# Expert rows scaled by their gates and added to x1 in DRAM by an accumulating scatter, in a hybrid encoder block with a top-4 mixture of experts

## The chip, the core and the metric

The program runs on one core of one Trainium2 chip. The metric is the device time of one execution in microseconds; the median of several runs counts. The profiler recorded one further execution, from which all rows below come. TensorE is called PE, VectorE DVE, ScalarE ACT, GpSimd POOL and SyncE SP.

## The reference

One layer works on 512 tokens of width 1024. Attention and an S5 mixer, a projection and a gated residual give x1. The change touches what follows.

```
x  = x + g1 * mix                                  # called x1 below
h2 = rms_norm(x, norm2_w) * (1 + sc2) + sh2
logits = h2 @ router_w + router_b
top_vals, top_idx = top_k(logits, 4); gates = softmax(top_vals)
each token's row of h2 goes to its 4 of 32 experts; per expert:
    z = xb @ w1 + b1                                # w1 1024 x 2048
    act = min(z_even, 7) * sigmoid(1.702 * min(z_even, 7)) * (clip(z_odd, -7, 7) + 1)
    y = act @ w2 + b2                               # w2 1024 x 1024
x  = x + g2 * sum over the 4 experts of gate * y    # g2: a vector of 1024, one for all tokens
```

All data is float32. The experts' weights are 384 MB at 12 MB for each expert, and each of them is read once.

## The kernel before, in words

Five engine programs run side by side, and semaphores order them. After attention, the S5 mixer and the projection, four tiles of 128 tokens are routed. For each tile t DVE forms x1, ACT stores it to the DRAM tensor `x1_rows` (L795) and computes the squares for the norm, DVE forms h2, PE transposes it and multiplies by the router, DVE takes the top four and the mask (L1158) and scales the gates (L1160, L1161). DVE is in order, so x1 of tile t+1 stands behind the gates of tile t. After the fourth tile DVE counts the rows of each expert and gives every (token, choice) pair a slot.

Slots come in blocks of 32, each for one expert; this input makes 80 blocks. A block takes 128 partitions, since every 1024-wide row is cut into four quarters (TILES = 4) of 256 columns (ZW), one under the other: partition 32j+r holds quarter j of row r. The block loop has a body on each engine:

- PE: up projections (8 weight pieces), a transpose of half of the activations, `rows(b + 3)` (16 matmuls of a one-hot matrix with `tok_id`, L1545, which give the row numbers of the block after next but one), the transpose of the gathered rows, down projections (4 pieces) into bank 2.
- DVE: `gated` twice (L1223 to L1228), `rows` (L1200, L1201), the gather indices (L1205), the one-hot matrix for a later block (`slots`, 128x2048), `pass_on` (L1213), the scatter indices (L1208), and the eviction of bank 2 into `y_rows_sb` (L1258).
- POOL: gather of h2 rows (L567), a copy of the scatter indices (L581) that waits until the former scatter has landed, and the scatter (L586) that waits for the eviction. The scatter writes quarter rows of 1 KB into `ys_rows`, at token*4+choice; slots of a block with no token get an index beyond the bound and write nothing.
- SP: weight pieces of 1 MB into 21 slots of SBUF (L370), each as soon as PE is done with what the slot held (`w_used`).

After the last scatter has landed, SP loads x1 (2 MB, L399) and all expert rows (8 MB, L401) into SBUF; DVE combines them for each of the four tiles by gate (L1265, L1267), multiplies by gate2 and adds x1 (L850); SP stores two halves of 64 rows for each tile (L407). Token s = 8j+i stands in row 64i+j of the work tensors, so a store goes to rows of `out` that are eight apart.

Of the kernel before, what the change touches and what calls it, by code (L numbers as in the profile page):

```python
# [25 lines left out]
BF16 = mybir.dt.bfloat16  # L26
# [6 lines left out]
P = 128  # L33
# [7 lines left out]
STEPS = 8  # L41
# [25 lines left out]
UNUSED = 4096.0  # L67
# [27 lines left out]
def program(nc, I, out):  # L95
# [8 lines left out]
    with ctx:  # L104
# [83 lines left out]
        def pack(name, shape, dt=F32):  # L188
# [24 lines left out]
        tokid = pack("tok_id", [P, NT * TOPK, 4], BF16)  # L213
# [3 lines left out]
        jc = pack("col_group", [P, 2])  # L217
        idx = pack("row_idx", [P, 4], I32)
        idf = pack("row_idx_f", [P, 2])
        warm = pack("table_warm", [P, 2])  # L220
        ones = pack("ones", [P, P])
# [13 lines left out]
        fing = at("final_rows", A, [P, 16, D])  # L235
        fx1 = at("final_x1", B, [P, NT, D])
        facc = at("final_acc", B + 16, [P, NT, D])
# [4 lines left out]
            "u_rows": [512, 512], "y_rows": [512, 512], "x1_rows": [S, D], "h2_rows": [S, D],  # L242
            "ys_rows": [S * TOPK, D]}.items()}
# [10 lines left out]
          oh_ready idx_mm idx_ready idx_next idx_out xs_loaded idx_sum scat_ready xs_tr x_ev  # L254
          w_used g_min g_sg lin_step act_ready act_tr act_ev y2_ev y2_stored
          fin_rows0 fin_g1 fin_g2 fin_g3 fin_done fin_stored""".split()
# [12 lines left out]
        ys_v = dram["ys_rows"].rearrange("s (j d) -> (s j) d", j=TILES)  # L269
# [6 lines left out]
        def _(sp):  # L276
# [105 lines left out]
            for k in range(2):  # L382
                sp.wait_ge(s[f"x1_stored{k}"], 32)
                sp.wait_ge(s[f"h2_stored{k}"], 32)
# [27 lines left out]
        def _(pool):  # L412
# [109 lines left out]
            for j in range(TILES):  # L522
                ch(pool.memset(jc[BLK * j:BLK * j + BLK, 0:1], float(j)))
                ch(pool.memset(jc[BLK * j:BLK * j + BLK, 1:2], UNUSED * TILES + j))
# [1106 lines left out]
```

## Time and the profile before

| | |
|---|---|
| median of 3 runs | 1990.88 us (1990.62 to 1990.98) |
| the profiled execution | 1993.48 us |
| its span in the trace | 1991.7 us |
| PE busy | 1613.1 us (81%) |
| DVE busy | 858.8 us (43%) |
| ACT busy | 319.7 us (16%) |
| POOL busy | 543.7 us (27%) |
| moved by DMA | 496.60 MB, mean 249 GB/s |

Busy shares are means over stages that differ: PE and DMA take turns at being the limit in the experts' stage, and neither PE nor ACT works in the last 47 us.

### The profile page before, as it was taken

To read this page: it belongs to the slowest core of one execution; us is meant where nothing else is said; L and a number is where in the kernel's file an instruction comes from. 1 tells how busy PE (TensorE), PEld (TensorE's weight loads), DVE (VectorE), ACT (ScalarE), POOL (GpSimd) and SP (SyncE) were. 2 spreads that over 40 slices of the span, in tenths; PEclk is the share of its full clock that TensorE was granted. 3 is DMA by queue.
4 is the path that set the end of the run, shared out by engine and by line. 5 is a ranking of instruction groups with operands and counts; after the bars stand their busy time and mean duration, and the time that the engine had idled before them with its cause. 6 is when DMAs were issued, how large, how long until landed. Compare 5 with 4: busy or idle time off the path is not lost.

```text
span 1991.7 us, 48483 instructions
## 1 busy us (share of the span) xinstructions
PE 1613.1 (81%) x20092; PEld 895.1 (45%) x20092; DVE 858.8 (43%) x1985; ACT 319.7 (16%) x866; POOL 543.7 (27%) x600
## 2 busy tenths in 40 slices
PE   5956999777959399997978899999999978776660
PEld 3425455445824255553534455555555534233220
DVE  3992031887453444443423344444444423222125
ACT  2005122554112111110101011111111101000000
POOL 2700006898160022222212222222222212111010
PEclk8987999998588699998989899999999989688675
DMA  8843510000437725099899986767694999999996
GB/s 267 295 171 72 99 7 1 1 1 0 128 90 273 267 77 216 21 359 408 343 409 408 408 332 241 289 258 280 269 366 175 364 408 408 408 409 408 408 375 253
DMA packets 156815, 496.60 MB, mean 249 GB/s; under 512 B 26240, under 2 KB 30412, under 8 KB 155984
## 3 DMA queue, kind: packets, MB, share of 16 engines
q1 hardware_dynamic: 144864, 470.63, 62.4%
q0 software_dynamic: 8224, 19.26, 2.8%
q10 hardware_dynamic: 3632, 5.32, 0.8%
q8 instruction: 75, 1.23, 0.3%
q14 instruction: 20, 0.16, 0.0%
HBM read 476.28 MB, written 18.87 MB: 249 GB/s over the span
## 4 chain that ended last, share of the span: by engine, by line
PE 49%; DMA 26%; DVE 10%; POOL 9%; ACT 2%; issue 2%; SPq 1%; ACTq 0%; DVEq 0%; POOLq 0%
PE bank L1565 33%; DMA w_ring<-mlp_w 23%; PE bank L1476 3%; PE bank L1366 3%; PE bank L1584 2%; PE bank L1358 1%; PE bank L1557 1%; DVE in_ops L850 1%; POOL scan_tmp L484 1%; DVE tmp L850 1%; PE bank L1545 1%; POOL state_ri L485 1%; POOL state_ri L491 1%; POOL scan_tmp L480 1%; POOL scan_tmp L483 1%
## 5 line engine op out<-in xcount | busy, mean ns | idle before, releaser
L1565 PE MATMUL bank<-w_ring,xs_T 128*32 128x256 f32 x10240 | 647.0, 405 | 86.6 <-DMA w_ring<-mlp_w 86.6
L1565 PEld LDWEIGHTS bank<-w_ring,xs_T 128*32 128x32 f32 x10240 | 334.9, 115 | 359.8 <-DMA w_ring<-mlp_w 143.9
L567 POOL DMA_INDIRECT xs<-h_rows,row_idx x82 | 189.6, 2312 | 845.2 <-DVE row_idx L1205 830.1
L1565 PE MATMUL bank<-w_ring,act_T 128*32 128x256 f32 x5120 | 330.6, 397 | 78.5 <-DMA w_ring<-mlp_w 54.6
L1223 DVE TENSOR_SCALAR glu<-bank 128x128 f32<-128x128 f32 x160 | 46.7, 292 | 605.2 <-PE bank L1565 605.2
L1565 PEld LDWEIGHTS bank<-w_ring,act_T 128*32 128x32 f32 x5120 | 153.8, 113 | 198.2 <-ACT act_T L833 54.9
L850 DVE TENSOR_TENSOR slot_onehot<-iota_slots,slots 128x2048 bf16<-128x2048 f32 x83 | 189.4, 2282 | 1.0 <-DVE slots L1186 1.0
L586 POOL DMA_INDIRECT ys_rows<-y_rows_sb,row_idx x80 | 82.4, 1030 | 218.7 <-DVE y_rows_sb L1258 216.5
L829 ACT ACTIVATE sigmoid<-glu 128x128 f32<-128x128 f32 x160 | 49.0, 306 | 571.3 <-DVE glu L1223 571.3
L833 ACT ACTIVATE act_T<-bank 128x128 f32<-128x128 f32 x160 | 44.4, 278 | 518.1 <-PE bank L1584 518.1
L1295 PE MATMUL bank<-dense_ring,c_bcast 128*128 128x512 f32 x192 | 92.5, 644 | 12.0 <-DVE modulation L850 9.9
L1366 PE MATMUL bank<-dense_ring,h_T 128*128 128x512 f32 x192 | 83.3, 593 | 0.1
L1557 PE MATMUL bank<-b_cat,expert_sel 96*32 96x256 bf16 x960 | 74.1, 292 | 0.7 <-ACT xs_T L825 0.5
L1418 PE MATMUL bank<-qk_T,q_T_masked 128*128 128x512 f32 x128 | 68.3, 661 | 5.2 <-ACT q_T_masked L720 3.2
L1476 PE MATMUL bank<-w_out,cat_T 128*128 128x512 f32 x128 | 62.7, 652 | 11.7 <-DVE cat_T L1126 10.1
L1295 PEld LDWEIGHTS bank<-dense_ring,c_bcast 128*128 128x128 f32 x192 | 39.2, 207 | 64.0 <-issue 63.6
L1258 DVE COPY y_rows_sb<-bank 128x256 f32<-128x256 f32 x80 | 34.0, 425 | 77.0 <-PE bank L1565 77.0
L1058 DVE TENSOR_REDUCE att_small<-bank 128x1 f32<-128x512 f32 x64 | 41.0, 680 | 48.8 <-PE bank L1418 48.2
L1545 PEld LDWEIGHTS bank<-tok_id,slot_onehot 128*128 128x128 bf16 x1312 | 50.6, 101 | 13.9 <-issue 9.5
L1366 PEld LDWEIGHTS bank<-dense_ring,h_T 128*128 128x128 f32 x192 | 36.2, 190 | 44.4 <-issue 44.0
L1545 PE MATMUL bank<-tok_id,slot_onehot 128*128 128x4 bf16 x1312 | 45.5, 165 | 12.3 <-DVE slot_onehot L850 12.3
L1584 PEld LDWEIGHTS bank<-ident,lin 128*128 128x128 f32 x160 | 22.6, 141 | 71.3 <-issue 71.3
(307 smaller groups left out, 1791.1 us busy)
## 6 DMA issues: line engine op xcount, KB each, us to landing
w_ring<-mlp_w SPq DMA_DIRECT2D x384, 1024.0 KB, 18.9
dense_ring<-ada_w SPq DMA_DIRECT2D x12, 2048.0 KB, 7.9
dense_ring<-w_in SPq DMA_DIRECT2D x4, 2048.0 KB, 8.1
final_rows<-ys_rows SPq DMA_DIRECT2D x4, 2048.0 KB, 19.0
w_out<-w_out SPq DMA_DIRECT2D x1, 4096.0 KB, 16.4
modulation<-ada_b SPq DMA_DIRECT2D x1, 3072.0 KB, 20.2
x_tile<-x SPq DMA_DIRECT2D x8, 256.0 KB, 4.6
toeplitz<-kpad SPq DMA_DIRECT2D x16, 128.0 KB, 5.1
```

What stands on the lines that cost most here:

```text
L567: pool.indirect_dma_start(out=xs[:], out_offset=None, in_=h2_v, in_offset=bass.IndirectOffsetOnAxis(ap=idx[:, 0:1], axis=0), bounds_check= ...
L586: pool.indirect_dma_start(out=ys_v, in_=ysb[:], in_offset=None, out_offset=bass.IndirectOffsetOnAxis(ap=idx[:, 3:4], axis=0), bounds_check ...
L829: act.activation(sg[:, q, :], glu[:, q, :], ACT.Sigmoid, scale=1.702).then_inc(s["g_sg"], 1)
L850: return dve.tensor_tensor(o, a, b_, op)
L1295: last = mm(bank[ada_bank(n)][:], cbc[:, k, :], ring[:, n % RING, k, :], start=(k == 0), stop=(k == KT - 1))
L1366: last = mm(bk[:], hT[:, k, t * P:(t + 1) * P], ring[:, c % RING, k, :], start=(k == 0), stop=(k == KT - 1))
L1418: mm(bank[2 * (n % 2) + c][:], qm[:, t % 2, g % 4, g // 4, :], qkT[:, 1, g // 4, :], start=True, stop=True).then_inc(s["sc_mm"], 1)
L1476: last = mm(bank[2 * (t % 2) + k][:], catT[:, c, t * P:(t + 1) * P], wout[:, c, 512 * k:512 * k + 512], start=(c == 0), stop=(c == KT - 1))
L1545: last = mm(bank[6][:, 0:4], ohs[:, q, :], tokid[:, q, :], start=(q == 0), stop=(q == NT * TOPK - 1))
L1557: mm(bk[BLK * j:BLK * j + BLK, 0:ZW], selE[:, e, :], bcat[:, first + ZW * j:first + ZW * j + ZW], start=True, stop=False)
L1565: last = mm(bk[BLK * j:BLK * j + BLK, 0:ZW], x(h0 + i), w[:, i, ZW * j:ZW * j + ZW], start=False, stop=(stop and i == 1))
L1584: last = tr(bank[4 + q][:, h * P:(h + 1) * P], lin[:, q, h * P:(h + 1) * P], ident[:])
```

## The change

The gates no longer wait in SBUF for the end. They travel with the row numbers: `tok_id` has six columns in place of four, three for the row number (with a one for "slot is used") and three for the gate, split into three bf16 parts whose sum is the gate in float32. The splitting is five small DVE operations for each tile in the router loop. `rows` sums the three gate columns into `gate_queue`, `next_gate` shifts that queue by one at the head of each block, and the eviction multiplies by the gate (a scalar for each partition) and by `gate2_quarters`, gate2 cut into quarters, which POOL copies once. The scatter gets `compute_op=ALU.add` and goes to `x1_rows`, which has 32 more rows: unused slots add zeros there, each to a row of its own, so every scatter writes 128 quarter rows. ACT fills these 32 rows with one more store. At the end SP copies `x1_rows` to `out` from DRAM to DRAM in four transfers.

The core of the diff:

```diff
-        tokid = pack("tok_id", [P, NT * TOPK, 4], BF16)
+        tokid = pack("tok_id", [P, NT * TOPK, 6], BF16)
...
             sp.wait_ge(s["y2_stored"], n_blocks * 16 + 16)
-            sp.dma_start(fx1[:], dram["x1_rows"].rearrange("(t p) n -> p t n", p=P)).then_inc(s["fin_rows0"], 16)
-            for t in range(NT):
-                sp.dma_start(fing[:, TOPK * t:TOPK * t + TOPK, :].rearrange("p k d -> p (k d)"),
-                             dram["ys_rows"][t * P * TOPK:(t + 1) * P * TOPK, :]
-                             .rearrange("(p k) d -> p (k d)", k=TOPK)).then_inc(s[f"fin_g{t}" if t else "fin_rows0"], 16)
-            for t in range(NT):
-                sp.wait_ge(s["fin_done"], t + 1)
-                for k in range(2):
-                    sp.dma_start(ov[2 * t + k], facc[64 * k:64 * k + 64, t, :]).then_inc(s["fin_stored"], 16)
-            sp.wait_ge(s["fin_stored"], 32 * NT)
+            sum_rows = dram["x1_rows"][0:S, :].rearrange("(i j) d -> i j d", i=STEPS)
+            for h in range(4):
+                sp.dma_start(ov[2 * h:2 * h + 2], sum_rows[2 * h:2 * h + 2]).then_inc(s["fin_stored"], 16)
+            sp.wait_ge(s["fin_stored"], 16 * 4)
...
             for j in range(TILES):
+                ch(pool.tensor_copy(g2q[BLK * j:BLK * j + BLK, :], mod[BLK * j:BLK * j + BLK, 5, ZW * j:ZW * j + ZW]))
...
-                pool.indirect_dma_start(out=ys_v, in_=ysb[:], in_offset=None,
+                pool.indirect_dma_start(out=sum_v, in_=ysb[:], in_offset=None,
                                         out_offset=bass.IndirectOffsetOnAxis(ap=idx[:, 3:4], axis=0),
-                                        bounds_check=last_row, oob_is_err=False).then_inc(s["y2_stored"], 16)
+                                        bounds_check=last_row, oob_is_err=True, compute_op=ALU.add).then_inc(s["y2_stored"], 16)
...
                 act.dma_start(dram["x1_rows"][t * P:(t + 1) * P, :], x1[:, t % 2, :]).then_inc(s[f"x1_stored{t % 2}"], 16)
+                if t == NT - 1:
+                    act.dma_start(dram["x1_rows"][S:S + BLK, :], x1[0:BLK, t % 2, :]).then_inc(s[f"x1_stored{t % 2}"], 16)
...
                 ch(dve.tensor_scalar(gat[:, t, :], gat[:, t, :], gs[:, 1:2], None, ALU.mult))
+                g3 = tokid[:, TOPK * t:TOPK * t + TOPK, 3:6]
+                ch(dve.tensor_copy(g3[:, :, 0], gat[:, t, :]))
+                ch(tt(gr[:, 0, :], gat[:, t, :], g3[:, :, 0], ALU.subtract))
+                ch(dve.tensor_copy(g3[:, :, 1], gr[:, 0, :]))
+                ch(tt(gr[:, 1, :], gr[:, 0, :], g3[:, :, 1], ALU.subtract))
+                dve.tensor_copy(g3[:, :, 2], gr[:, 1, :]).then_inc(s["gate_cols"], 1)
...
                 dve.tensor_reduce(idf[:, 0:1], bank[6][:, 0:2], AX.X, ALU.add).then_inc(s["idx_sum"], 1)
-                dve.tensor_reduce(idf[:, 1:2], bank[6][:, 0:4], AX.X, ALU.add).then_inc(s["idx_sum"], 1)
-                dve.wait_ge(s["idx_sum"], v * 2)
+                dve.wait_ge(s["idx_sum"], v * 3 - 2)
+                dve.scalar_tensor_tensor(idf[:, 1:2], bank[6][:, 2:3], jc[:, 2:3], idf[:, 0:1], ALU.mult, ALU.add).then_inc(s["idx_sum"], 1)
+                dve.wait_ge(s["gate_next"], v * 2)
+                dve.tensor_reduce(gq[:, 2:3], bank[6][:, 3:6], AX.X, ALU.add).then_inc(s["idx_sum"], 1)
+                dve.wait_ge(s["idx_sum"], v * 3)
+
+            def next_gate(v):
+
+                dve.tensor_copy(gq[:, 0:1], gq[:, 1:2]).then_inc(s["gate_next"], 1)
+                dve.wait_ge(s["gate_next"], v * 2 - 1)
+                dve.tensor_copy(gq[:, 1:2], gq[:, 2:3]).then_inc(s["gate_next"], 1)
...
             with dve.Fori(0, n_blocks) as b:
+                dve.wait_ge(s["y2_ev"], b + 1)
+                next_gate(b + 3)
                 gated(0, b)
...
                 dve.wait_ge(s["w_used"], b * CPE + CPE)
-                dve.tensor_copy(ysb[:], bank[2][:, 0:ZW]).then_inc(s["y2_ev"], 1)
-
-            dve.wait_ge(s["fin_rows0"], 32)
-            for t in range(NT):
-                if t:
-                    dve.wait_ge(s[f"fin_g{t}"], 16)
-                o = facc[:, t]
-                ch(dve.tensor_scalar(o, fing[:, TOPK * t], gat[:, t, 0:1], None, ALU.mult))
-                for k in range(1, TOPK):
-                    ch(dve.scalar_tensor_tensor(o, fing[:, TOPK * t + k], gat[:, t, k:k + 1], o, ALU.mult, ALU.add))
-                ch(tt(o, o, mod[:, 5], ALU.mult))
-                tt(o, o, fx1[:, t], ALU.add).then_inc(s["fin_done"], 1)
+                dve.scalar_tensor_tensor(ysb[:], bank[2][:, 0:ZW], gq[:, 0:1], g2q[:], ALU.mult, ALU.mult).then_inc(s["y2_ev"], 1)
```

Three places of the program, as the engines get it. SP's queue at the end of the program, before: the last weight pieces, then ten loads and stores (the counts stand behind the shapes).

```order
L394 REGISTER_ALU
L370 DMA w_ring_81<-mlp_w 128x2x1024
L397 TENSOR_LOAD block_ends
L397 ISA x2
L398 ISA
L399 DMA final_x_182<-x_rows 128x4x1024
L401 DMA final_rows<-ys_rows 128x4096 x4
L407 DMA out<-final_acc 64x1024 x8
```

The same place of the changed kernel. `x_rows` is the work tensor in DRAM, and both sides of the four copies are in DRAM.

```order
L392 REGISTER_ALU
L368 DMA w_ring_81<-mlp_w 128x2x1024
L395 TENSOR_LOAD block_ends
L395 ISA x2
L396 ISA
L399 DMA out<-x_rows 2x64x1024 x4
```

The loads and stores with 128 or 64 steps in their first dimension are gone; four copies of 512 KB have 2 steps in it, then 64 rows of 1024.

DVE's queue in the router loop, from the mask of the third tile to x1 of the fourth, before:

```order
L1158 TENSOR_REDUCE mask<-onehot_155 128x32
L1160 RECIPROCAL gate_sum<-gate_sum 128x1
L1161 TENSOR_SCALAR gates<-gates,gate_sum 128x4
L850 TENSOR_TENSOR x_tile<-bank,modulation 128x512 x2
L850 TENSOR_TENSOR x_tile<-x_tile,x_again 128x1024
```

And in the changed kernel:

```order
L1157 TENSOR_REDUCE mask<-onehot_155 128x32
L1159 RECIPROCAL gate_sum<-gate_sum 128x1
L1160 TENSOR_SCALAR gates<-gates,gate_sum 128x4
L1162 CAST tok_id<-gates 128x4
L849 TENSOR_TENSOR gate_rest<-gates,tok_id 128x4
L1164 CAST tok_id<-gate_rest 128x4
L849 TENSOR_TENSOR gate_rest<-gate_rest,tok_id 128x4
L1166 CAST tok_id<-gate_rest 128x4
L849 TENSOR_TENSOR x_tile<-bank,modulation 128x512 x2
L849 TENSOR_TENSOR x_tile<-x_tile,x_again 128x1024
```

Five operations that depend on each other now stand between the gates and the next tile's x1.

DVE's queue in the block loop, from the sums of the row numbers to the eviction, before:

```order
L1200 TENSOR_REDUCE row_idx_f<-bank 128x1
L1201 TENSOR_REDUCE row_idx_f<-bank 128x1
L1202 REGISTER_ALU
L1250 ISA
L1205 TENSOR_SCALAR row_idx<-row_idx_f,col_group 128x1
L850 TENSOR_TENSOR slot_onehot<-iota_slots,slots 128x2048
L1195 REGISTER_ALU
L1196 TENSOR_SCALAR iota_slots<-iota_slots 128x128
L1254 REGISTER_ALU
L1212 REGISTER_ALU
L1213 COPY row_idx<-row_idx 128x1
L1208 TENSOR_SCALAR row_idx<-row_idx_f,col_group 128x1
```

And in the changed kernel (the eviction behind it is the L1277 of the diff's last line, and two copies of `next_gate` stand at the loop's head):

```order
L1205 TENSOR_REDUCE row_idx_f<-bank 128x1
L1206 ISA
L1207 SCALAR_TENSOR_TENSOR row_idx_f<-bank,col_group,row_idx_f 128x1
L1209 TENSOR_REDUCE gate_queue<-bank 128x1
L1269 ISA
L1219 TENSOR_SCALAR row_idx<-row_idx_f,col_group 128x1
L849 TENSOR_TENSOR slot_onehot<-iota_slots,slots 128x2048
L1200 REGISTER_ALU
L1201 TENSOR_SCALAR iota_slots<-iota_slots 128x128
L1226 REGISTER_ALU
L1227 COPY row_idx<-row_idx 128x1
L1222 TENSOR_SCALAR row_idx<-row_idx_f,col_group 128x1
```

The second sum has become two dependent operations, and the gather indices come one operation later.

## Rows read from the trace of the kernel before

**Rows 1.** The page's chain that ended last: shares of the span by engine.

```profile
PE 49%; DMA 26%; DVE 10%; POOL 9%; ACT 2%; issue 2%; SPq 1%; ACTq 0%; DVEq 0%; POOLq 0%
```

**Rows 2.** Scatters (POOL, x = count) by stretch: length, busy, PEclk, DMA share, GB/s.

```profile
697.00:875.00 178.00, 13.41 (x13) 0.99 0.36 139
875.00:1150.00 275.00, 17.51 (x17) 0.90 0.99 395
1150.00:1592.00 442.00, 35.02 (x34) 0.99 0.73 285
1592.00:1945.00 353.00, 16.48 (x16) 0.78 1.00 400
```

**Rows 3.** Two stretches: length, PE, weight loads, DVE, ACT, POOL busy, PEclk, DMA, GB/s.

```profile
875.00:1150.00 275.00, 228.95 (x3712) 121.24 (x3708) 92.39 (x262) 26.73 (x97) 57.97 (x49) 0.90 0.99 395
1150.00:1592.00 442.00, 424.30 (x7736) 247.13 (x7728) 197.40 (x556) 57.47 (x209) 122.26 (x104) 0.99 0.73 285
```

**Rows 4.** Scatters in windows of 25 us, one with two, one with none.

```profile
1675.00:1700.00 25.00, 2.06 (x2) 1.00 1.03 407
...
1825.00:1850.00 25.00, 0.00 (x0) 0.64 1.03 408
```

**Rows 5.** Timeline of the end: start, duration, engine, line, count, [idle before].

```profile
1943.77 1.03 POOL L586 DMA_INDIRECT ys_rows<-y_rows_sb,row_idx  x1 [6.20 <-DVE y_rows_sb L1258]
1946.12 0.37 SPq L399 DMA_DIRECT2D final_x<-x_rows  x1
1946.52 2.12 SPq L401 DMA_DIRECT2D final_rows<-ys_rows  x4
1958.98 0.75 DVE L1265 TENSOR_SCALAR final_acc<-final_rows,gates 128x1024 f32<-128x1024 f32 x1 [16.06 <-DMA final_rows<-ys_rows]
...
1987.67 1.10 SPq L407 DMA_DIRECT2D out<-final_acc  x2
```

**Rows 6.** DMA: POOL's queue (packets, MB, share); issues (count, KB, us to landing).

```profile
q0 software_dynamic: 8224, 19.26, 2.8%
...
out<-final_acc SPq DMA_DIRECT2D x8, 256.0 KB, 3.1
```

**Rows 7.** The scatter's line alone, its last row.

```profile
DMA to landing us min/median/max: 2.3/5.8/7.3
```

**Rows 8.** Timeline of the router loop's last tile and of the first block's indices.

```profile
658.62 0.23 DVE L1161 TENSOR_SCALAR gates<-gates,gate_sum 128x4 f32<-128x4 f32 x1
658.89 1.29 DVE L850 TENSOR_TENSOR x_tile<-bank,modulation 128x512 f32<-128x512 f32 x2
...
661.47 0.33 ACTq L795 DMA_DIRECT2D x_rows<-x_tile  x1
...
676.34 0.23 DVE L1161 TENSOR_SCALAR gates<-gates,gate_sum 128x4 f32<-128x4 f32 x1
...
676.98 0.69 DVE L850 TENSOR_TENSOR count_cmp<-bank,thresholds 128x512 f32<-128x512 f32 x1 [0.41 <-PE bank L1535]
...
686.87 0.16 DVE L1200 TENSOR_REDUCE row_idx_f<-bank 128x1 f32<-128x2 f32 x1 [0.49 <-PE bank L1545]
...
687.14 0.21 DVE L1205 TENSOR_SCALAR row_idx<-row_idx_f,col_group 128x1 int32<-128x1 f32 x1
```

**Rows 9.** Timeline of one block where PE never waits, and the next one's start.

```profile
712.93 1.05 POOL L586 DMA_INDIRECT ys_rows<-y_rows_sb,row_idx  x1 [1.76 <-DVE y_rows_sb L1258]
...
723.54 0.20 POOL L581 COPY row_idx<-row_idx 128x1 int32<-128x1 int32 x1
...
724.20 0.43 DVE L1258 COPY y_rows_sb<-bank 128x256 f32<-128x256 f32 x1
...
725.48 1.03 POOL L586 DMA_INDIRECT ys_rows<-y_rows_sb,row_idx  x1 [1.74 <-DVE y_rows_sb L1258]
...
727.76 0.29 DVE L1223 TENSOR_SCALAR glu<-bank 128x128 f32<-128x128 f32 x1 [3.14 <-PE bank L1565]
...
732.11 0.29 PE L1557 MATMUL bank<-b_cat,expert_sel 96*32 96x256 bf16 x4
```

More of the change, by code:

```diff
@@ L216, in program @@
         pm = pack("part_mod", [P, 4])
-        jc = pack("col_group", [P, 2])
+        jc = pack("col_group", [P, 3])
         idx = pack("row_idx", [P, 4], I32)
@@ L220, in program @@
         warm = pack("table_warm", [P, 2])
+        gq = pack("gate_queue", [P, 4])
+        gr = pack("gate_rest", [P, 2, TOPK])
         ones = pack("ones", [P, P])
@@ L253, in program @@
           r_mm lg_ready g_exp mask_ready pos_mm blocks_ready consts2 bias_src bias_ready sel_ready d_ready
-          oh_ready idx_mm idx_ready idx_next idx_out xs_loaded idx_sum scat_ready xs_tr x_ev
+          oh_ready idx_mm idx_ready idx_next idx_out xs_loaded idx_sum gate_cols gate_next scat_ready xs_tr x_ev
           w_used g_min g_sg lin_step act_ready act_tr act_ev y2_ev y2_stored
-          fin_rows0 fin_g1 fin_g2 fin_g3 fin_done fin_stored""".split()
+          fin_stored""".split()
         s = {n: sem(n) for n in names}
@@ L382, in _ @@
             for k in range(2):
[L383 removed]
+                sp.wait_ge(s[f"x1_stored{k}"], 32 + 16 * k)
                 sp.wait_ge(s[f"h2_stored{k}"], 32)
@@ L530, in _ @@
                 ch(pool.iota(pm[32 * q:32 * q + 32, 0:1], pattern=[[1, 1]], base=0, channel_multiplier=1, allow_small_or_imprecise_dtypes=True))
-            for col, pat, mult in ((0, [[0, NT], [0, TOPK]], 4), (1, [[TOPK * P, NT], [0, TOPK]], 0),
-                                   (2, [[0, NT], [1, TOPK]], 0)):
+            for col, pat, mult in ((0, [[0, NT], [0, TOPK]], TILES), (1, [[TILES * P, NT], [0, TOPK]], 0)):
                 ch(pool.iota(tokid[:, :, col].rearrange("p (t k) -> p t k", k=TOPK), pattern=pat, base=0,
                              channel_multiplier=mult, allow_small_or_imprecise_dtypes=True))
-            ch(pool.memset(tokid[:, :, 3:4], -UNUSED))
+            ch(pool.memset(tokid[:, :, 2:3], 1.0))
             ch.sync()
@@ L558, in _ @@
             pool.wait_ge(s["h2_stored1"], 32)
+            for k in range(2):
+                pool.wait_ge(s[f"x1_stored{k}"], 32 + 16 * k)
             pool.wait_ge(s["blocks_ready"], 2)
             n_blocks = pool.value_load(nbi[0:1, E - 1:E], min_val=1, max_val=MAXB)
-            last_token, last_row = pool.to_reg(S * TILES - 1), pool.to_reg(S * TOPK * TILES - 1)
+            last_token, last_row = pool.to_reg(S * TILES - 1), pool.to_reg((S + BLK) * TILES - 1)
             def gather(first):
@@ L1200, in rows @@
                 dve.tensor_reduce(idf[:, 0:1], bank[6][:, 0:2], AX.X, ALU.add).then_inc(s["idx_sum"], 1)
-                dve.tensor_reduce(idf[:, 1:2], bank[6][:, 0:4], AX.X, ALU.add).then_inc(s["idx_sum"], 1)
-                dve.wait_ge(s["idx_sum"], v * 2)
+                dve.wait_ge(s["idx_sum"], v * 3 - 2)
[7 more added lines that the diff above has]
+                dve.tensor_copy(gq[:, 1:2], gq[:, 2:3]).then_inc(s["gate_next"], 1)
             def gather_rows():
-                dve.tensor_scalar(idx[:, 0:1], idf[:, 0:1], TILES / TOPK, jc[:, 0:1], ALU.mult, ALU.add).then_inc(s["idx_ready"], 1)
+                dve.tensor_scalar(idx[:, 0:1], idf[:, 0:1], jc[:, 0:1], None, ALU.add).then_inc(s["idx_ready"], 1)
             def scatter_rows(v):
-                dve.tensor_scalar(idx[:, 1:2], idf[:, 1:2], float(TILES), jc[:, 1:2], ALU.mult, ALU.add).then_inc(s["idx_next"], 1)
+                dve.tensor_scalar(idx[:, 1:2], idf[:, 1:2], jc[:, 1:2], None, ALU.add).then_inc(s["idx_next"], 1)
             def pass_on(v):
@@ L1232, in _ @@
             slots(1)
+            ch(dve.memset(gq[:], 0.0))
+            next_gate(1)
             rows(1)
+            next_gate(2)
             gather_rows()
@@ L1540, in _ @@
             pe.wait_ge(s["sel_ready"], 1)
+            pe.wait_ge(s["gate_cols"], NT)
             def rows(v):
@@ L1544, in rows @@
                 for q in range(NT * TOPK):
-                    last = mm(bank[6][:, 0:4], ohs[:, q, :], tokid[:, q, :], start=(q == 0), stop=(q == NT * TOPK - 1))
+                    last = mm(bank[6][:, 0:6], ohs[:, q, :], tokid[:, q, :], start=(q == 0), stop=(q == NT * TOPK - 1))
                 last.then_inc(s["idx_mm"], 1)
```

15 lines of the change are left out of this document (7 added, 8 removed).

## The prediction

> **What bounds the kernel now.** I read the chain that ended last first: PE has 49% of the span and DMA 26% [rows 1], so neither alone is the limit. Then I cut the experts' stage into four stretches, with the scatters in each [rows 2]. From 697 to 875 us the DMA share is 0.36, and from 1150 to 1592 PE works 424 of 442 us [rows 3]: there PE sets the pace. From 1592 to 1945 the share is 1.00 at 400 GB/s: the weights set it. Between them, 875 to 1150, both nearly do: share 0.99, PE busy 229 of 275 us. Last I read the timeline of the end [rows 5]: scatter issued at 1943.77, loads from 1946.12, first combining operation at 1958.98, last two stores from 1987.67, end of the span at 1991.7. These 47.9 us after the last scatter's issue are serial, and the change works on them.
>
> **What it removes.** All of that but the scatter: 12.8 us of loading (1958.98 - 1946.12) and 28.7 us of combining (1987.67 - 1958.98), then the last stores. Nothing covers it.
>
> **What stands there instead.** The last scatter, 2.35 us from issue to SP's next step before (1946.12 - 1943.77), reads 128 KB more; at the 408 GB/s of a full window [rows 4] that is 0.3 us, so 2.7. Then four DRAM-to-DRAM copies of 512 KB. A store of 256 KB lands 3.1 us after its issue [rows 6]; 0.64 us of that is data at 408 GB/s, so 2.4 us are fixed. The issues of later copies lie under the data of the first. The open price is the data time of 2 MB. No row shows such a copy. The rates are bounded by rows: 408 GB/s on all 16 DMA engines is 25.5 GB/s for each, and the 4 MB that the first combining operation waited for took 12.8 us, 20.5 GB/s for each. The number of engines is bounded too: 16 at best (2.1 MB / 408 GB/s = 5.1 us). At worst the first dimension of the transfer decides how it is shared. Every load, store and gather of the kernel before has 16 or more steps there; the new copies have 2 on their `out` side. With two engines, the same two for all four copies, 2.1 MB / 51 GB/s = 41.1 us (51 us at the slower rate). I take two engines at 25.5 GB/s: the instruction carries nothing else by which to split, and the rows below 16 steps that would refute it don't exist. The end is then 2.7 + 2.4 + 41.1 + 0.4 (from the last store's landing, 1988.2 + 3.1, to the end of the span) = 46.6 us, against 47.9: **1.3 us saved**, not forty.
>
> The Trainium skill, page "DMA: Bandwidth & Descriptors", section "Why a DMA increments its semaphore by 16 and not by 1", states such a rule: the largest k up to 16 that divides the slowest dimension of both sides is the number of engines, and on the hardware path they are the lowest-numbered k. No run here shows it yet. By that rule k is 2 here and the copies share one pair. The Trainium skill's page "Collectives: The Full Stack", section "The bandwidth ceiling: the fold count and why AG ≠ RS ≠ AR", gives 31 GB/s for an engine in that setting; an estimate from it is 34 us for the copies and 8 us saved.
>
> **The router loop and the first block.** These add to a serial path. In the third tile x1 of the fourth follows the gates directly: L1161 at 658.62, x1 at 658.89 [rows 8]. One small dependent operation costs some 0.2 us there (0.27 from one start to the next here), so five are 1.0 us. In the first two tiles PE is in the projection's matmuls meanwhile; they cost nothing. ACT issues one more store before the squares: its sibling takes 0.33 us, +0.35. In the fourth tile the five end 1.0 us later, of which 0.41 us were idle before L850 at 676.98: +0.6. In the first block, sum to gather indices took 0.27 us (686.87 to 687.14); now it is three dependent operations and two copies of `next_gate`, 0.9 us, so +0.6. Together **+2.5 us**. The first block's weights are there and DMA rests (share 0.36 in [rows 2]), so the start of the experts' stage shifts and all behind it, 1 to 1. POOL's four copies of gate2 lie in its wait for the bias rows, and would cost about a microsecond if that cover were gone.
>
> **In the block, where PE sets the pace.** From one scatter to the next are 12.55 us (712.93, 725.48) [rows 9]. `next_gate` stands at the head of DVE's body, where DVE idles 3.14 us before L1223. `rows` takes some 0.35 us more; the one-hot matrix, index copy and eviction move back by that, the eviction from 724.20 to about 724.6, and PE asks for bank 2 at 732.11. The eviction itself (0.43 us for a copy) could double and stay under that. The matmuls of `rows` have two more columns, and their weight load sets their pace. What waits for a longer scatter: POOL's index copy at 723.54, then DVE's index copy and eviction, then the next scatter, 1.94 us after that copy starts. So a landing of up to 12.55 - 1.94 = 10.6 us costs nothing; now it is 5.8 us in the median and 7.3 at most [rows 7]. **0 us.**
>
> **In the block, where DMA sets the pace.** A window with two scatters moves 407 GB/s, one with none 408 [rows 4]: a scatter's bytes push weights aside. POOL's queue moved 19.26 MB [rows 6], 10.75 of it the 82 gathers of 131 KB; so a scatter wrote 0.105 MB. Now each writes 0.131 MB, and an addition must also read 0.131 MB of destination. If the engines' reading side is the limit, it has 0.262 MB instead of 0.105: 0.157 MB / 408 GB/s = 0.385 us for each scatter. If reading the destination is free, 0.06 us. I take the upper price, since the share of all 16 engines is 1.00, for all 16 scatters of the last stretch (6.2 us) and for half of the 17 from 875 to 1150 (3.3 us), where PE has half the say: **+9.5 us**. Bounds: 33 x 0.06 = 2 and 33 x 0.385 = 13. An addition that holds its engine longer than its bytes would be above that.
>
> The Trainium skill says in that same section of "Collectives: The Full Stack" that an add in the DMA path needs two source reads and that this, and not the arithmetic, halves its rate. No row here tests it; by it the price would be the upper one taken.
>
> **Sum.** -1.3 + 2.5 + 9.5 = +10.7 us. The profiled execution (1993.48) becomes 2004.2. It lies 2.6 us above the median of the runs, so the median should be 1990.88 + 10.7 = **2001.6 us**.
>
> **Rivals.**
> - *The copies run on all engines* (faster; 0.17). The end is 2.7 + 2.4 + 5.1 + 0.4 = 10.6 us, 37.3 saved, -25.3 in all: 1965.6 us. For it: everything else in the trace runs at the full rate. Against: nothing else has an outermost dimension of 2. The sum is even where the copies take 41.1 - 10.7 = 30.4 us, so from three engines (27.4 us) upward the change wins, and at four (20.6 us) by 10 us.
> - *The addition is nearly free and the pair quick* (0.2). Two engines, 2 us for the scatters: -1.3 + 2.5 + 2 = +3.2, 1994.1 us; a pair some 15% quicker than 25.5 GB/s each would take 6 more off: 1988.
> - *The addition is slow enough to lead the block* (slower; 0.1). Past 10.6 us to landing, each further microsecond stands in the 34 blocks from 1150 to 1592: at 12 us, 34 x 1.4 = 48 us, 2049 us. For it: nothing overlaps one scatter with the next. Against: a landing of 7.3 us would have to grow by 45% with 0.4 us of added bytes.
> - *The forecast's case* (0.53): 1994 to 2015, with the slower pair (51 us) at its upper end.
>
> **Range and chances.** 1987 to 2025 takes in the forecast's case and the cheap addition and part of the slow one, and leaves out the copies on all engines. I take 0.2% (4 us) as about what a measurement of this kernel can tell from no change. Faster than 1986.9: 0.17 for the first rival and 0.03 from the quick pair, 0.20. Within 4 us: most of the second, 0.17. Slower: 0.63.
>
> **What would show it.** Between the last scatter's landing and the end: four copies in SP's queue, about 43 us at some 50 GB/s with a DMA share near 0.13 if two engines work; 8 us at a share near 1 if all do. Landing of the scatters: medians of 6 to 7 us are the forecast, above 10 the slow rival. The last stretch's start and all before it back to the first block should come 2.5 us later, plus what the second stretch adds. The distance of scatters in the second stretch should stay 12.55 us. From 1592 on the same work should take 6 us longer. The forecast is wrong if the copies are shared by more than three engines, or if the scatters' landing passes 10.6 us.

## The result, and the profile after

| | before | after |
|---|---|---|
| median | 1990.75 us (1988.52 to 1990.98, 4 runs) | 2004.89 us (2003.03 to 2006.99, 4 runs) |
| ratio | | 1.0068, 95% interval 1.0053 to 1.0083 |
| profiled execution, span | 1993.48, 1991.7 us | 2006.99, 2005.2 us |
| last scatter issued | 1943.77 us | 1958.48 us |
| from there to the end of the span | 47.9 us | 46.7 us |

The change is 14 us slower. The spans differ by 13.5 us, and the last two lines split them: everything up to the last scatter's issue costs 14.7 us more, and the end gives 1.2 us back. The ratios in this text leave out one execution of e4_four (2652.25 us) and one of e7_best (1992.54 us), in which the granted clock was lower (0.552 and 0.849, against 0.885 and 0.889).

The end first. The timeline of the changed kernel (start, duration, engine, line, count):

```profile
1957.13 0.48 DVE L1277 SCALAR_TENSOR_TENSOR y_rows_sb<-bank,gate_queue,gate_quarters 128x256 f32<-128x256 f32 x1 [4.08 <-PE bank L1575]
1958.48 1.60 POOL L583 DMA_INDIRECT x_rows<-y_rows_sb,row_idx  x1 [5.95 <-DVE y_rows_sb L1277]
1962.19 19.32 SPq L399 DMA_DIRECT2D out<-x_rows  x4
```

A window inside the copies, with nothing else at work (length, busy and count of PE, weight loads, DVE, ACT, POOL, then PEclk, DMA share, GB/s):

```profile
1965.00:2000.00 35.00, 0.00 (x0) 0.00 (x0) 0.00 (x0) 0.00 (x0) 0.00 (x0) 0.50 0.13 52
```

The DMA share is 0.13, two engines of sixteen, at 52 GB/s for the pair. The scatter takes 3.7 us to SP's next step instead of 2.35 [rows 5], then the copies take 43.0 us to the end of the span.

The scatters of the changed kernel by stretch. The borders are moved by 2.5 to 5 us, so that each stretch holds as many scatters as its sibling in [rows 2], but for the last scatter:

```profile
697.00:877.50 180.50, 20.83 (x13) 0.98 0.41 140
877.50:1155.00 277.50, 27.17 (x17) 0.88 1.01 389
1155.00:1597.00 442.00, 54.30 (x34) 0.99 0.77 285
1597.00:1958.00 361.00, 23.95 (x15) 0.78 1.02 397
```

I set the borders, so the lengths measure nothing; where the time is lost is read from the table of shifts below. The PE-paced stretch has 34 scatters at a DMA share of 0.77 (0.73 before), and the last one has 397 GB/s. POOL needs 1.60 us for each scatter (54.30 / 34) and needed 1.03. POOL's queue has more packets (packets, MB, share of 16 engines' span), to be read against [rows 6]:

```profile
q0 software_dynamic: 15904, 21.35, 5.3%
HBM read 467.89 MB, written 19.01 MB: 243 GB/s over the span
```

That is 7680 packets more, 96 for each of 80 scatters. The 2.1 MB more are the zeros of the unused slots; the page's bytes do not count the read of the destination.

The router loop's third tile and the first block, for [rows 8] (timeline):

```profile
659.72 0.23 DVE L1160 TENSOR_SCALAR gates<-gates,gate_sum 128x4 f32<-128x4 f32 x1
659.98 0.18 DVE L1162 CAST tok_id<-gates 128x4 bf16<-128x4 f32 x1
...
660.80 0.17 DVE L1166 CAST tok_id<-gate_rest 128x4 bf16<-128x4 f32 x1
660.90 1.29 DVE L849 TENSOR_TENSOR x_tile<-bank,modulation 128x512 f32<-128x512 f32 x2
...
663.84 0.45 ACTq L794 DMA_DIRECT2D x_rows<-x_tile  x1
...
689.89 0.16 DVE L1205 TENSOR_REDUCE row_idx_f<-bank 128x1 f32<-128x2 f32 x1
...
690.66 0.20 DVE L1219 TENSOR_SCALAR row_idx<-row_idx_f,col_group 128x1 int32<-128x1 f32 x1
...
691.77 2.46 POOL L564 DMA_INDIRECT xs<-h_rows,row_idx  x1 [98.53 <-DVE row_idx L1219]
...
696.13 0.69 PE L1561 MATMUL bank<-ident,xs 128*128 128x128 f32 x2 [2.30 <-DMA xs<-h_rows,row_idx]
```

The same gather of the kernel before and the transpose that waits for it:

```profile
688.26 2.45 POOL L567 DMA_INDIRECT xs<-h_rows,row_idx  x1 [96.02 <-DVE row_idx L1205]
...
694.93 0.69 PE L1551 MATMUL bank<-ident,xs 128*128 128x128 f32 x2 [4.62 <-DMA xs<-h_rows,row_idx]
```

The gather is issued 3.5 us later, but its transpose starts only 1.2 us later: 4.4 us after the issue instead of 6.7. The reason is what else is landing. Windows at the gather, of the kernel before (three) and the changed one (two):

```profile
690.00:692.00 2.00, 0.31 (x12) 0.22 (x9) 0.23 (x2) 0.00 (x0) 1.31 (x2) 0.50 1.04 414
692.00:694.00 2.00, 0.00 (x0) 0.00 (x0) 0.00 (x0) 0.00 (x0) 0.00 (x0) 0.50 0.71 278
694.00:696.00 2.00, 0.69 (x2) 0.29 (x2) 0.99 (x4) 0.35 (x1) 0.00 (x0) 0.50 0.01 5
```

```profile
692.00:694.00 2.00, 0.59 (x16) 0.50 (x16) 1.41 (x2) 0.00 (x0) 2.00 (x1) 0.50 0.98 393
694.00:696.00 2.00, 0.00 (x0) 0.00 (x0) 0.44 (x3) 0.00 (x0) 0.83 (x2) 0.50 0.43 139
```

All 16 engines are busy with weights when the gather is issued. By the trace's records of single packets, the last weight packet ends at 694.1 us before and at 695.2 us in the changed kernel, and the transpose starts 0.8 and 0.9 us behind it. In all thirteen traces of this text that distance is 0.8 to 1.2 us, whereas the gather's issue lies 4.3 to 6.7 us ahead of the transpose. The burst of weights sets the start of the first block, and the later gather is covered by it.

Last, two blocks where PE sets the pace, for [rows 9]:

```profile
714.42 1.65 POOL L583 DMA_INDIRECT x_rows<-y_rows_sb,row_idx  x1 [1.81 <-DVE y_rows_sb L1277]
...
722.65 2.34 POOL L564 DMA_INDIRECT xs<-h_rows,row_idx  x1 [6.58 <-DVE row_idx L1219]
725.00 0.20 POOL L578 COPY row_idx<-row_idx 128x1 int32<-128x1 int32 x1
...
725.64 0.48 DVE L1277 SCALAR_TENSOR_TENSOR y_rows_sb<-bank,gate_queue,gate_quarters 128x256 f32<-128x256 f32 x1
726.99 1.61 POOL L583 DMA_INDIRECT x_rows<-y_rows_sb,row_idx  x1 [1.79 <-DVE y_rows_sb L1277]
```

The distance is 12.57 us (12.55 before). The index copy that must wait for the scatter's landing starts as soon as the gather's issue is over (722.65 + 2.34 = 724.99), so the landing is under 10.6 us and leads nothing. The page prints no landing for the adding scatter, but the trace has the events of its semaphore: from issue to the last of them are 7.8 us in the median and 9.0 at most over 80 scatters, with 15 or all of its 16 events recorded (in the kernel before the same reading gives the 5.8 and 7.3 of [rows 7]).

**Where the time goes, scatter by scatter.** The table lists the start of scatter number b, less the start of the same scatter in the kernel before. "Growth" is the last column less the first. All runs below are in it, since it separates the experts' stage from what happens ahead of it, which differs by up to 4 us between kernels that are the same there (b=0 from -2.3 to +1.7). Each row is one trace against one trace, and the one of the kernel before (1993.48 us) is 2.6 us above its median.

```
kernel              b=0    b=15    b=36    b=64    b=79   growth   to the end
after              +1.5    +1.5    +8.9    +8.9   +14.7    13.2      46.7
e1_plain           -1.7    -1.7    -2.3    -2.3    -1.4     0.3      45.5
e2_rows64          -0.3    -0.4    +6.8    +6.8   +13.1    13.5      13.5
e11_64again        -2.3    -2.2    +4.6    +4.7   +10.7    13.0      13.8
e4_four            -1.7    -1.7    +5.5    +5.6   +11.1    12.8      27.1
e6_eight           +1.7    +1.7    +8.8    +8.9   +13.8    12.1      16.9
e3_skip            +1.0    +1.0    +5.8    +5.8    +8.8     7.8      46.7
e9_64skip          -2.0    -2.0    +2.2    +2.3    +5.5     7.5      13.1
e10_64plain        -0.1    -0.1    +3.4    +3.5    +4.1     4.2      12.5
e8_before_add      -1.0    -1.0    +2.1    +2.1    +5.2     6.2      49.1
e5_twice           +1.3    +7.3   +17.0   +29.0   +34.5    33.2      46.8
e7_best            +0.4    +0.4    +3.4    +3.4    +6.5     6.0      14.0
```

In the changed kernel the shift is flat up to block 15, grows by 7.4 us up to block 36, is flat to block 64 and grows by 5.8 us to the last: 21 and 15 scatters, 0.37 us for each of the 36 on average, all of them where the weights' DMA sets the pace for most of the time.

### The profile page after: what moved, and what is told of

The parts are those of the page before. It is cut to its first block, busy times and chain, and to the rows that moved or that the text cites. A ratio compares the mean times of both kernels' runs of the same rounds, so it can differ in the third digit from the quotient of the medians.

```text
span 2005.2 us, 48724 instructions
## 1 busy us (share of the span) xinstructions
PE 1620.8 (81%) x20092; PEld 897.5 (45%) x20092; DVE 878.6 (44%) x2228; ACT 319.8 (16%) x866; POOL 592.6 (30%) x607
## 3 DMA queue, kind: packets, MB, share of 16 engines
q0 software_dynamic: 15904, 21.35, 5.3%
HBM read 467.89 MB, written 19.01 MB: 243 GB/s over the span
## 4 chain that ended last, share of the span: by engine, by line
PE 48%; DMA 25%; DVE 9%; POOL 9%; issue 3%; ACT 3%; SPq 1%; ACTq 0%; DVEq 0%; POOLq 0%
PE bank L1575 32%; DMA w_ring<-mlp_w 23%; PE bank L1484 3%; PE bank L1374 3%; PE bank L1594 1%; PE bank L1366 1%; DVE in_ops L849 1%; PE bank L1567 1%; POOL scan_tmp L476 1%; DVE tmp L849 1%; PE bank L1555 1%; POOL state_ri L477 1%; POOL state_ri L483 1%; POOL scan_tmp L472 1%; POOL scan_tmp L475 1%
## 5 line engine op out<-in xcount | busy, mean ns | idle before, releaser
L1237 DVE TENSOR_SCALAR glu<-bank 128x128 f32<-128x128 f32 x160 | 46.7, 292 | 571.4 <-PE bank L1575 571.4
L583 POOL DMA_INDIRECT x_rows<-y_rows_sb,row_idx x80 | 127.8, 1598 | 216.2 <-DVE y_rows_sb L1277 200.4
L1277 DVE SCALAR_TENSOR_TENSOR y_rows_sb<-bank,gate_queue,gate_quarters 128x256 f32<-128x256 f32 x80 | 38.1, 477 | 70.8 <-PE bank L1575 70.8
L1555 PE MATMUL bank<-tok_id,slot_onehot 128*128 128x6 bf16 x1312 | 45.6, 166 | 13.3 <-DVE slot_onehot L849 13.3
```

The source lines that it names most:

```text
L583: pool.indirect_dma_start(out=sum_v, in_=ysb[:], in_offset=None, out_offset=bass.IndirectOffsetOnAxis(ap=idx[:, 3:4], axis=0), bounds_chec ...
L1237: dve.tensor_scalar(g, z[:, 0, :], 7.0, None, ALU.min).then_inc(s["g_min"], 1)
L1555: last = mm(bank[6][:, 0:6], ohs[:, q, :], tokid[:, q, :], start=(q == 0), stop=(q == NT * TOPK - 1))
```

## The experiments

The theory: the copies at the end use as many engines as the first dimension of the transfer lets them, and the addition costs engine time in the DMA-paced blocks alone. The rivals: the copies are slow for what they are (DRAM to DRAM), however they are cut; and the growth in the blocks comes from something else in the change (`next_gate`, the sums, the eviction, 128 rows instead of 102).

**The copies cut otherwise: e2_rows64, e4_four, e6_eight.** The same bytes each time.

```diff
-            for h in range(4):
-                sp.dma_start(ov[2 * h:2 * h + 2], sum_rows[2 * h:2 * h + 2]).then_inc(s["fin_stored"], 16)
+            for h in range(8):
+                sp.dma_start(ov[h], sum_rows[h]).then_inc(s["fin_stored"], 16)
```

That is e2_rows64, eight transfers with 64 steps in the first dimension. e4_four has two transfers with 4 steps, and e6_eight one with 8:

```diff
+            for h in range(2):
+                sp.dma_start(ov[4 * h:4 * h + 4], sum_rows[4 * h:4 * h + 4]).then_inc(s["fin_stored"], 16)
```

```diff
+            for h in range(1):
+                sp.dma_start(ov[8 * h:8 * h + 8], sum_rows[8 * h:8 * h + 8]).then_inc(s["fin_stored"], 16)
```

> Same bytes in the final copy, but eight copies with 64 steps in their first dimension in place of four with 2. Theory (two engines carry the four copies because 2 is their first dimension): the end after the last scatter takes about 11 us instead of 46.7, the kernel about 1969 us, DMA share near 1 in the copies. Rival (a DRAM-to-DRAM copy is slow by itself, or the 32 KB pitch is): the end stays above 40 us, the kernel at 2004 us.

> Two final copies with 4 steps in the first dimension. Theory (the first dimension is the number of engines): data time of the copies halves from 40 to 20 us, the end takes about 26 us, the kernel about 1984 us, DMA share near 0.25 there. Rival (copies always use two engines, or the rate is that of DRAM to DRAM): about 2004 us.

> One final copy with 8 steps in its first dimension. Theory (the first dimension is the number of engines): data time 10 us in place of 40 (two steps) and 20 (four), the end about 17 us, the kernel about 1975 us, DMA share about 0.5 in the copy. Rival (what counts is the number of copies in flight, or 4 KB rows in all): as with two copies, 27 us, or longer.

Measured: e2_rows64 1971.8 us, ratio 0.9901 (0.9887 to 0.9915); e4_four 1983.8 us, 0.9957 (0.994 to 0.9974); e6_eight 1974.7 us, 0.9911 (0.9893 to 0.9929). Windows inside the copies, four steps, eight steps and 64 steps, each from the trace of its kernel; the last two numbers are the DMA share and GB/s:

```profile
1960.00:1980.00 20.00, 0.00 (x0) 0.00 (x0) 0.00 (x0) 0.00 (x0) 0.00 (x0) 0.50 0.25 100
```

```profile
1963.00:1972.00 9.00, 0.00 (x0) 0.00 (x0) 0.00 (x0) 0.00 (x0) 0.00 (x0) 0.50 0.50 198
```

```profile
1963.00:1968.00 5.00, 0.00 (x0) 0.00 (x0) 0.00 (x0) 0.00 (x0) 0.00 (x0) 0.50 0.94 290
```

With 2, 4 and 8 steps the share is 0.13, 0.25 and 0.50 and the rate 52, 100 and 198 GB/s: the steps are the engines, some 25 GB/s each, whether four transfers or one carry them. With 64 steps nearly all 16 work, but at 290 / 16 = 18 GB/s each, which is in line with the end taking 13.5 us where 11 were expected. From the last scatter's issue the end takes 46.7, 27.1, 16.9 and, with 64 steps, 13.5 us. The rival, that the copies are slow however they are cut, falls. The Trainium skill's rule that I set beside the estimate (page "DMA: Bandwidth & Descriptors", section "Why a DMA increments its semaphore by 16 and not by 1") agrees in all four cases; that the pair is the same for all four transfers agrees too, since four transfers in flight still show a share of 0.13. The 31 GB/s for an engine of the Trainium skill's page "Collectives: The Full Stack" (section "The bandwidth ceiling: the fold count and why AG ≠ RS ≠ AR") isn't met: 26 here.

**The addition taken away: e1_plain, and e10_64plain with 64-step copies.** These scatters overwrite rows of x1, so the sums over experts and with x1 are left out; all bytes written and all instructions stay.

```diff
-                                        bounds_check=last_row, oob_is_err=True, compute_op=ALU.add).then_inc(s["y2_stored"], 16)
+                                        bounds_check=last_row, oob_is_err=True).then_inc(s["y2_stored"], 16)
```

> Leaves out the addition: the scatter overwrites x1 rows, 128 quarter rows each time, all else as in the changed kernel. Theory (the addition's read of the destination takes DMA time, and the DMA-paced blocks pay it): about 0.32 us less for each of some 36 scatters in DMA-paced stretches, 11 to 12 us less than the changed kernel, about 1993 us; the last scatter starts near 1946.5 in place of 1958.5; what is left over the kernel before is 1.5 us of start and 0.06 us for each scatter of zeros. Rival (the 13 us come from the 25% more quarter rows or from the DVE work in the loop): 2002 us or more.

> As the eight transfers of 64 rows, without the addition: the scatter overwrites (the sums of the experts and x1 are left out). If the addition in the DMA-paced stretches is worth 12 to 13 us whatever the end looks like, this is 12 to 15 us below its sibling that adds, near 1958. If only part of the difference of the earlier pair came from the addition, it is less than 10 us below.

Measured: e1_plain 1989.84 us, ratio 0.9997 (0.9986 to 1.0007); e10_64plain 1956.48 us, ratio 0.9831 (0.9818 to 0.9844), 12.7 us under e11_64again, with which it shared chip and runs. The scatter's group in e1_plain, and its queue (ns min/median/max, first and last start; packets, MB, share):

```profile
L583 POOL DMA_INDIRECT x_rows<-y_rows_sb,row_idx x80: 1027/1032/1049, 711.3 to 1942.4; - x80
```

```profile
q0 software_dynamic: 8224, 21.35, 3.1%
```

One word of the instruction is worth 12.7 us here and 2004.89 - 1989.84 = 15.1 us in the pair on two chips (by the ratios 1.0068 and 0.9997, each against the kernel before on its own chip, 14 us): the whole loss. The bytes on the page are the same (21.35 MB), the packets fall back to 8224 and POOL's time to 1.03 us. So the five gate operations, the queue of gates, the longer eviction and the 2.1 MB of zeros together cost about as much as the end gives back, within the interval of 0.1%. The growths agree less well than the times: 0.3 us in e1_plain, 4.2 in e10_64plain, whose scatters are the same. The trace of e10_64plain is its slowest execution (1962.04 us against a median of 1956.48). Single traces carry some 4 us of such spread over the whole stage, and that is the grain at which the growths below can be read. In the last stretch both growths are small (0.9 and 0.6 us, against 5.8 in the changed kernel).

What changes in the packets is on the page, of the changed kernel and of e1_plain:

```profile
DMA packets 163319, 488.33 MB, mean 244 GB/s; under 512 B 25592, under 2 KB 39976, under 8 KB 163000
```

```profile
DMA packets 155639, 488.33 MB, mean 246 GB/s; under 512 B 25592, under 2 KB 29736, under 8 KB 155320
```

The adding scatters have 10240 small packets more, 128 for each, and 7680 packets more in all. So each of them moves its 128 rows as 128 packets of 1 KB, where the plain one has 32 packets of 4 KB. By the records of single packets in the last stretch the small ones take 101 ns and the large ones, gathers among them, 170 ns: 12.9 against 5.4 us, or 0.47 us more of all 16 engines for each scatter.

**The zeros dropped: e3_skip, and e9_64skip with 64-step copies.**

```diff
-            last_token, last_row = pool.to_reg(S * TILES - 1), pool.to_reg((S + BLK) * TILES - 1)
+            last_token, last_row = pool.to_reg(S * TILES - 1), pool.to_reg(S * TILES - 1)
...
-                                        bounds_check=last_row, oob_is_err=True, compute_op=ALU.add).then_inc(s["y2_stored"], 16)
+                                        bounds_check=last_row, oob_is_err=False, compute_op=ALU.add).then_inc(s["y2_stored"], 16)
```

> Unused slots get an index beyond the bound and write nothing, the addition stays. Theory (bytes set the price): a fifth fewer quarter rows, 0.05 MB of reading less for each scatter, 0.13 us each, 36 of them in DMA-paced stretches, some 4 to 5 us less: about 2000 us. Rival (the price of an addition is fixed for a scatter): no change, 2004 us.

> As the eight transfers of 64 rows, but rows of unused slots are dropped instead of added as zeros. If each scatter's price in the DMA-paced stretches goes by its bytes, 20 to 40% of the rows fall away there and 4 to 5 us are gained against the sibling that adds the zeros: growth 8 us, time 0.2 to 0.25% below it. If dropping does not pay, as the timed medians of the earlier pair have it, both are within 1 us.

> The changed kernel with the final copies in eight transfers of 64 rows each, the same program as the one measured at a ratio of 0.990, now beside the two below. Both theories: about 0.990 of the time before, last scatter issue to end 13.5 us, growth of the scatters' shift from the first block to the last 13 us.

Measured: e3_skip 2005.25 us, ratio 1.0067 (1.0054 to 1.008); e9_64skip 1969.47 us, 0.9897 (0.9882 to 0.9912); e11_64again, its sibling with the zeros, 1969.21 us, 0.9887 (0.9871 to 0.9904). The queue of e3_skip:

```profile
q0 software_dynamic: 15904, 19.27, 4.7%
```

The bytes fall by the zeros, and the share of packets' time from 5.3% to 4.7%; the packets' number stays. Both traces show a growth of 7.5 to 7.8 us instead of 12 to 13.5. But both traces are of the quickest execution of their kernel (2001.03 and 1964.01 us), and the medians show nothing in either pair. The theory of bytes expected 4 to 5 us, and the timed runs don't bear that out. The traces say otherwise. From b=64 to b=79 the five kernels that add the zeros grow by 4.9 to 6.3 us, the four that drop them (with e7_best and e8_before_add) by 3.0 to 3.2, and the two plain ones by 0.6 and 0.9; and the trace of e7_best is not a quick one (1966.03 us, median 1964.7). Of the rows of these 15 scatters two fifths are dropped. Whether dropping the zeros pays is open.

**Each scatter done twice without addition: e5_twice.** The second writes the same rows into a spare tensor (no sums again). It was to show what 0.131 MB more cost without any addition.

```diff
+                pool.indirect_dma_start(out=spare_v, in_=ysb[:], in_offset=None,
+                                        out_offset=bass.IndirectOffsetOnAxis(ap=idx[:, 3:4], axis=0),
+                                        bounds_check=last_row, oob_is_err=True).then_inc(s["y2_stored"], 16)
```

> Leaves out the addition and scatters the same 128 quarter rows twice in each block, once over x1 rows and once into a spare tensor, so that a block reads and writes 0.262 MB by plain copies. If bytes read set the price, two plain scatters cost what one addition costs: from the first scatter to the last 13 us more than before, against 0.3 us measured for one plain scatter; the kernel at about 2001 us. If an addition costs through its handling and not its bytes, the second plain scatter costs little: growth below 4 us, the kernel near 1993 us.

Measured: 2026.17 us, ratio 1.0166 (1.0151 to 1.0181). The expectation missed, and why is in its timeline:

```profile
764.16 3.64 PE L1579 MATMUL bank<-w_ring,xs_T 128*32 128x256 f32 x64
...
767.12 0.97 POOL L587 DMA_INDIRECT spare_rows<-y_rows_sb,row_idx  x1 [0.31 <-issue]
...
767.73 4.09 PE L1579 MATMUL bank<-w_ring,xs_T 128*32 128x256 f32 x64
```

In the PE-paced blocks one of the two runs of 64 matmuls, the one right behind the second scatter, takes 4.09 us instead of 3.64, so these blocks lose too (+12 us from block 36 to 64, where every other kernel is flat). What slows it I have not settled. In the last stretch, where PE has slack, the growth is 34.5 - 29.0 = 5.5 us, beside 5.8 of the changed kernel: there a second plain scatter costs what the addition costs, in this one trace. That is what the prediction's reading of two data passes asks for, but the experiment as a whole is not clean.

**The addition alone, in the kernel before: e8_before_add.** The kernel before with its scatter adding; `ys_rows` is first filled from a weight matrix, so what comes out is the reference's plus those rows.

```diff
+            sp.dma_start(dram["ys_rows"], I["mlp1_w"][0, 0].rearrange("a (h n) -> (a h) n", h=2)).then_inc(s["ys_init"], 16)
...
+            pool.wait_ge(s["ys_init"], 16)
...
-                                        bounds_check=last_row, oob_is_err=False).then_inc(s["y2_stored"], 16)
+                                        bounds_check=last_row, oob_is_err=False, compute_op=ALU.add).then_inc(s["y2_stored"], 16)
```

> The kernel before with one thing changed: its scatter adds to the 8 MB of expert rows, which SP fills early, while DMA rests, by one copy from a weight matrix; so the result is that matrix plus the expert rows. Theory (the addition alone is the cost in the DMA-paced blocks): first to last scatter 7 to 8 us more than before, as with dropped zeros, the kernel about 8 us slower than before. Rival (the cost needs the longer DVE chain, or the additions' rows in x1): within 2 us of the kernel before.

Measured: 2001.04 us (1999.83 to 2004.04), ratio 1.0047 (1.0034 to 1.006), 9.5 us more than the 1991.52 of the kernel before beside it. Its scatter:

```profile
L588 POOL DMA_INDIRECT ys_rows<-y_rows_sb,row_idx x80: 1595/1597/1646, 711.9 to 1949.0; - x80
```

The addition costs alone most of what it costs in the change, in a kernel that has none of the rest. This kernel drops the unused rows, as the one before does. The growth of its trace (6.2 us) is less than the 9.5 us of the medians; 1.2 us more are in the end.

**Put together: e7_best.** 64-step copies, zeros dropped, no store by ACT for the 32 extra rows, and the gate operations of tiles 0 to 2 placed behind h2 of the next tile.

```diff
+            def split(t):
+                g3 = tokid[:, TOPK * t:TOPK * t + TOPK, 3:6]
...
                 tt(h2[:, t % 2], h2[:, t % 2], mod[:, 3], ALU.add).then_inc(s["h2_ready"], 1)
+                if t:
+                    split(t - 1)
...
+                if t == NT - 1:
+                    split(t)
```

> All that helped together: eight final copies of 64 rows, unused slots dropped by the bound (so no spare rows and no store for them), and the splitting of the gates of tiles 0 to 2 moved behind the next tile's h2, where DVE waits for PE. Theory: 33 us from the end, 4 us from the dropped zeros, 1 us from the router loop: about 1966 us, some 26 us below the kernel before in the same session. Rival (dropping zeros does not help, as its timed median said): 1970 us.

Measured: 1964.7 us, ratio 0.9858 (0.9842 to 0.9874), 26.8 us faster than the kernel before beside it (1991.52), the fastest version found. Against the ratios 0.9901 and 0.9887 of the 64-step copies alone the rest is worth 0.3 to 0.4%, 6 to 9 us on other chips' runs; which of its three parts gives that wasn't taken apart. The moved gate operations bring the first gather's issue 1.2 us forward, counted from the third tile's gates (30.9 us behind them instead of 32.1), but the first transpose only 0.4. So most of the 6 to 9 us would have to come from the dropped zeros, which gave nothing in the medians of the two pairs, or from the difference between chips.

## Why the prediction was right, and where its sizes were off

It said +10.7 us and slower; it was +14. The end and the scatter's price held. Two terms were off, in opposite directions: how many scatters pay was put 4.1 us too low, and the router loop 2.4 us too high. That they partly cancel is luck.

- **The end.** Two engines at 25.5 GB/s, 41.1 us, and 46.6 us in all: 46.7 measured, of which the copies' data 43.0 - 2.4 - 0.4 = 40.2 us (26 GB/s each) and the scatter's step 3.7 instead of 2.7. The rival with all engines is out. Another cut of the same bytes came near it: 13.5 us with 64 steps. The even point was put at three engines; three were not run, but with two the kernel lost and with four it won, at 0.9957, 8.5 us where 10 were forecast. The side estimate of 34 us for the copies gives 8.5 us saved by the prediction's own sum, not 8; it was not met.
- **The scatter's price in DMA-paced blocks.** 0.385 us forecast for each, 0.37 on average by the trace (13.2 / 36) and 12.7 / 36 = 0.35 by the medians of e11_64again and e10_64plain. The mis-sized term is how many pay: "half of the 17 from 875 to 1150" was 3.3 us, and blocks 16 to 36 cost 7.4. The DMA share there is 0.99 [rows 3], and although PE is busy 229 of 275 us, that seems to cover nothing of what is taken from the weights; nor does the stretch end at 1150: the shift grows at blocks 33 and 34 behind that. Counting all 21 at 0.385 gives 8.1 us instead of 3.3, and with it a sum of 15.5; the next item takes 2.4 from that and leaves 13.1. This count fits and is not proven: between blocks 30 and 36 the two plain kernels grow too, by 1.9 and 2.7 us, and the four that drop the zeros by 0.6 to 1.0, so a part of the 7.4 us goes with the zeros and not with the addition.
- **Router loop and first block.** 2.5 us forecast, 0.1 measured. The first transpose starts 1.2 us later, but the third tile's gates already start 1.1 us later (659.72 against 658.62), and in the other kernels of the table they start anywhere from 655.9 to 660.6. From the third tile's gates to x1 are 1.18 us instead of 0.27, +0.91 (forecast 1.0); ACT's store takes 0.45 (0.35); from the sums to the indices are 0.77 us instead of 0.27, +0.50 (0.6). The terms hold: from the third tile's gates to the gather's issue are 29.6 us before and 32.1 in the changed kernel, +2.4. What fails is the step "the first block's weights are there and DMA rests (share 0.36 in [rows 2])". That share is a mean over 178 us. Right behind the gather's issue the share was 1.04, and it fell to 0.01 only from 694 us on; the weights' burst ends 35.5 us behind the third tile's gates in both kernels, and the first transpose follows its end, at 36.3 and 36.4 us. The same two distances are 35.2 to 36.1 and 36.0 to 37.0 us in the other eleven traces. So the later gather was covered.
- **PE-paced blocks.** 0 us forecast; the shift from block 36 to 64 is flat in all kernels but e5_twice, with an addition or without. The landing, forecast at 6 to 7 us in the median, came to 7.8, and at most 9.0, under the 10.6 that would have led the block. POOL's 0.57 us more for a scatter and DVE's 0.05 more for an eviction were within the slack.
- **The cost behind the price.** The prediction took the second read of the destination as the reason. What is shown: the cost goes with the addition alone (e1_plain, e10_64plain, e8_before_add), comes with 96 more packets and 2.2% more packet time of the queue (5.3% against 3.1%, 44 us over 80 scatters, 0.55 us of all 16 engines each), and equals a second plain pass in the last stretch of e5_twice. The rule of the Trainium skill's page "Collectives: The Full Stack" (same section as above), that an add needs two source reads, is in line with this. A rival stands untested: the packets are also smaller. The trace gives bounds: a plain packet of 2 KB, of loads earlier in the kernel, takes 84 ns, so the 101 ns of an adding packet of 1 KB are more than those of a plain one of twice the size; but plain packets of 512 B take 66 ns in the median, so a part of the price may lie in the size alone. No plain scatter in packets of 1 KB was run. Open is also whether the price goes by the rows moved: the traces of the last stretch say so (3.0 to 3.2 us with two fifths of the rows dropped, 4.9 to 6.3 with all), the medians don't show it.

## What to carry to other kernels

Before a load, combine and store is replaced by a DRAM-to-DRAM copy, look at the first dimension of each transfer: the same 2 MB took 43.0 us with 2 steps there and 9.6 us with 64 (1960.78, the first issue in e2_rows64, to 1970.4), and this alone decided whether the change was a loss of 0.7% or a gain of 1%. The addition in the scatter cost nothing here where PE sets the pace, and about 0.37 us each where the DMA share is 0.99 or 1.00, although PE is busy for 83% of one of these stretches (229 of 275 us); so count such scatters by the DMA share. And operations put ahead of a gather moved its issue here and not its landing: read the DMA share in a window at that very moment, and not the mean of the stretch.

## What the runs showed of the hardware

- An indirect scatter of 128 rows of 1 KB takes POOL 1.60 us with an addition and 1.03 without, and has 96 packets more (128 of 1 KB at 101 ns instead of 32 of 4 KB at 170 ns, in the last stretch). From issue to landing it takes 7.8 us in the median, and 5.8 in the kernel before. The count of HBM bytes doesn't show its reads (467.89 MB read with and without).
- A second scatter right behind the first lengthened the 64 matmuls after it from 3.64 to 4.09 us at a PEclk of 1.00 in that stretch; one adding scatter did not.
- DRAM to DRAM, one engine moves 25 to 26 GB/s, with 2, 4 or 8 of them at work, and 18 with 16 at a share of 0.94.
- The rows of the first gather, issued at a DMA share of 1.0, were used 0.8 to 1.2 us after the last packet of the weights' burst in all thirteen traces, and 4.3 to 6.7 us after their issue.
